# Fewer idle matmuls, an earlier table load and an earlier signal in the norms between sub-layers

### What is the reference?

```python
def _rmsnorm(x, g):
    xf = x.astype(jnp.float32)
    y = xf * lax.rsqrt(jnp.mean(xf * xf, axis=-1, keepdims=True) + EPS)
    return (y * g.astype(jnp.float32)).astype(x.dtype)

def _pre(x, g, mod, k):
    return _rmsnorm(x, g) * (1.0 + mod[:, 3 * k + 1][:, None]) + mod[:, 3 * k][:, None]

def _post(x, y, g, mod, k, weight):
    return x + weight * mod[:, 3 * k + 2][:, None] * _rmsnorm(y, g)

# per layer, for the latent stream x; the same with other coefficients for the context stream xc
x = _post(x, _swiglu(_pre(x, g[0], mod_lat, 0), ffn1_gu[l], ffn1_down[l]), g[1], mod_lat, 0, 0.5)
h = _pre(x, g[2], mod_lat, 1) @ w_in[l]
...
x = _post(x, y, g[3], mod_lat, 1, 1.0)
x = _post(x, _swiglu(_pre(x, g[4], mod_lat, 2), ffn2_gu[l], ffn2_down[l]), g[5], mod_lat, 2, 0.5)
```

### What was edited?

The square sums of x are followed by three idle matmuls behind chunks 0 to 2, and by one behind chunks 3 to 6 (three before). A dummy square root on one column that nothing reads is put ahead of y's squares, in the FFN and in the mixer. The spread of the inverse root signals a semaphore of its own after the context's two blocks, and VectorE's first context operation waits for that one alone.

```diff
@@ make_norm, make_pre
+        N.ctx_nth = N.nth
@@ ffn_scalar and mix_scalar, ahead of the squares of y
+        load_root(act)
         for m in range(KC if N.tok0 else KC - 2):
             square_y(act, N, F, m)
@@
-    def spread_matmuls(pe, bank_ctx, bank_lat, tok0, columns):
+    def spread_matmuls(pe, bank_ctx, bank_lat, tok0, columns, done, done_ctx):
 
         for b in range(tok0 // 128, TOK // 128):
             bank, col = (bank_ctx, b * 128) if b < 2 else (bank_lat, b * 128 - CTX)
             ins = nc.tensor.matmul(ps[:, bank, col:col + 128], columns[:, b:b + 1].broadcast_to([128, 128]), ident[:],
                                    start=True, stop=True)
-        return ins
+            if b == 1:
+                ins.then_inc(done_ctx, 1)
+        ins.then_inc(done, 1)
@@ post_tensor
-        spread_matmuls(pe, 2, 3, N.tok0, rstd).then_inc(bc_y, 1)
+        spread_matmuls(pe, 2, 3, N.tok0, rstd, bc_y, bc_y_ctx)
@@ pre_tensor
             if N.after and m < KC - 1:
-                keep_clock(pe, 3)
+                keep_clock(pe, 3 if m < 3 else 1)
@@ pre_spread
-        spread_matmuls(pe, *N.banks, N.tok0, rstdX).then_inc(bc_x, 1)
+        spread_matmuls(pe, *N.banks, N.tok0, rstdX, bc_x, bc_x_ctx)
@@
+    def load_root(act):
+
+        nc.scalar.activation(rstd[:, 6:7], ones[:, 1:2], ACT.Sqrt)
@@ post_vector
-        dve.wait_ge(bc_y, N.nth + 1)
+        if N.tok0 == 0:
+            dve.wait_ge(bc_y_ctx, N.ctx_nth + 1)
         wait_back(dve, N)
         dsync(dve)
         for m in range(KC):
             for t0, t1, v in token_segments(N.tok0):
+                if m == 0 and v == LAT:
+                    dve.wait_ge(bc_y, N.nth + 1)
@@ pre_vector
-        dve.wait_ge(bc_x, N.nth + 1)
+        dve.wait_ge(bc_x if N.tok0 else bc_x_ctx, (N.nth if N.tok0 else N.ctx_nth) + 1)
         dsync(dve)
@@ pre_vector
             scaled(0, *c).then_inc(h_tmp_ctx, 1)
+            dve.wait_ge(bc_x, N.nth + 1)
             scaled(0, *l).then_inc(h_tmp, 1)
```

More of the change, by code:

```diff
@@ L262, in build @@
     rs_y = sem("rs_y")
-    bc_y = sem("bc_y")
+    bc_y, bc_y_ctx = sem("bc_y"), sem("bc_y_ctx")
     y_norm = sem("y_norm")
@@ L271, in build @@
     rs_x = sem("rs_x")
-    bc_x = sem("bc_x")
+    bc_x, bc_x_ctx = sem("bc_x"), sem("bc_x_ctx")
     h_tmp = sem("h_tmp")
```

### What did one profiled run look like?

One profiled execution on the slowest core, in us unless ns is written; L12 is line 12 of the kernel. 1 busy time (PEld: TensorE's weight loads), 2 busy tenths in 40 slices (PEclk: granted clock), 3 DMA queues, 4 the chain that ended last, 5 costly groups with the idle time before them and its releaser, 6 DMA issues.

```text
span 2709.3 us, 41131 instructions
## 1 busy us (share of the span) xinstructions
PE 2628.4 (97%) x17188; PEld 2452.7 (91%) x17188; DVE 1641.8 (61%) x2293; ACT 717.1 (26%) x1016; POOL 828.3 (31%) x1292
## 2 busy tenths in 40 slices
PE   6999999998999999999999999999999999999998
PEld 4999999998969899999999899999999868788886
DVE  5788878767563677667666733443334584544444
ACT  5221221213314322112112412122113414422222
POOL 1268877822140200000000248677552051000001
PEclk9999999999999999999999999999999999999999
DMA  9534544453464143443432322222223556233331
GB/s 332 148 110 161 158 142 138 152 181 121 125 182 141 40 132 114 133 127 117 134 124 86 90 83 84 92 87 91 92 94 140 166 158 187 71 94 98 97 94 63
DMA packets 340465, 337.19 MB, mean 124 GB/s; under 512 B 52528, under 2 KB 311224, under 8 KB 336696
## 3 DMA queue, kind: packets, MB, share of 16 engines
q1 hardware_dynamic: 279224, 204.07, 25.6%
q10 hardware_dynamic: 51840, 77.07, 8.5%
q0 software_dynamic: 9216, 53.42, 5.3%
HBM read 290.02 MB, written 44.50 MB: 123 GB/s over the span
## 4 chain that ended last, share of the span: by engine, by line
PE 87%; DVE 7%; ACT 2%; issue 2%; DMA 1%; POOL 1%; SPq 0%; DVEq 0%; ACTq 0%; POOLq 0%
PE ps L462 78%; PE ps L1617 2%; PE ps L1642 1%; POOL xT L1195 1%; DVE tmpN L1387 1%; DVE hL L1391 1%; PE ps L1237 1%; DMA adaW<-in_w_ada_dram 1%; PE ps L1584 1%; PE ps L1230 1%; PE ps L1215 1%; ACT wH L447 1%; PE ps L1631 1%; DMA xin<-in_x_dram 1%; PE ps L962 1%
## 5 line engine op out<-in xcount | busy, mean ns | idle before, releaser
L462 PE MATMUL ps<-hH,wH 128*128 128x384 f32 (+1 forms) x2928 | 1012.3, 346 | 6.2 <-DVE hL L1391 3.8
L462 PE MATMUL ps<-hH,wL 128*128 128x384 f32 (+1 forms) x2928 | 1004.2, 343 | 0.0
L462 PE MATMUL ps<-hL,wH 128*128 128x384 f32 (+1 forms) x2928 | 1003.9, 343 | 0.0
L454 DVE TENSOR_TENSOR wL<-raw,wH 128x1024 fp32r<-128x1024 f32 x300 | 389.7, 1311 | 476.2 <-ACT wH L447 474.8
L462 PEld LDWEIGHTS ps<-hH,wH 128*128 128x128 f32 x2928 | 549.5, 188 | 32.0 <-DVE hL L1391 6.2
L462 PEld LDWEIGHTS ps<-hH,wL 128*128 128x128 f32 x2928 | 549.6, 188 | 18.1
L462 PEld LDWEIGHTS ps<-hL,wH 128*128 128x128 f32 x2928 | 549.8, 188 | 17.8
L462 PE MATMUL ps<-midH,wH 128*128 128x384 f32 (+1 forms) x1232 | 424.1, 344 | 3.7 <-DVE yT L874 3.3
L447 ACT ACTIVATE wH<-raw 128x1024 fp32r<-128x1024 f32 x300 | 310.8, 1050 | 420.2 <-PE ps L462 405.2
L462 PE MATMUL ps<-midH,wL 128*128 128x384 f32 (+1 forms) x1232 | 421.5, 342 | 0.0
L462 PE MATMUL ps<-midL,wH 128*128 128x384 f32 (+1 forms) x1232 | 421.3, 342 | 0.0
(11 more groups left out here) (269 smaller groups left out, 2266.3 us busy)
## 6 DMA issues: line engine op xcount, KB each, us to landing
raw<-in_ffn_gu_dram SPq DMA_DIRECT2D x176, 512.0 KB, 3.8
adaW<-in_w_ada_dram ACTq DMA_DIRECT2D x40, 1536.0 KB, 6.9
raw<-in_ffn_down_dram SPq DMA_DIRECT2D x88, 512.0 KB, 3.7
x_d<-xT POOLq DMA_DIRECT2D x4, 3072.0 KB, 10.3
xT<-x_d POOLq DMA_DIRECT2D x4, 3072.0 KB, 10.9
W_d<-gW POOLq DMA_DIRECT2D x16, 512.0 KB, 3.7
VT_d<-gVT ACTq DMA_DIRECT2D x16, 512.0 KB, 3.0
raw<-in_w_in_dram SPq DMA_DIRECT2D x16, 512.0 KB, 4.7
```

The lines of the kernel that those rows point to most:

```text
L454: nc.vector.tensor_tensor(wL[:, n % SPLIT_SLOTS, :], raw[:, n % RAW_SLOTS, :], wH[:, n % SPLIT_SLOTS, :].bitcast(f32), ALU.subtract).then_ ...
L462: ins = nc.tensor.matmul(dst, a, b, start=first and n == 0, stop=last and n == 3 * len(pairs) - 1)
```

### How long did it take before?

| | |
|---|---|
| time, median of 3 runs | 2712.27 us (2710.0 to 2714.1) |
| the profiled execution's own time | 2711.14 us |
| its span | 2709.3 us |
| TensorE matmuls, busy | 2628.4 us (97%) |
| VectorE, busy | 1641.8 us (61%) |
| GpSimd, busy | 828.3 us (31%) |
| ScalarE, busy | 717.1 us (26%) |
| chain that ended last | PE 87%, DVE 7%, ACT 2%, issue 2% |

### Faster or slower?

New time over old: 0.9949, so faster.

The changed kernel takes 2698.1 us (median of 5 runs, 2694.72 to 2699.14); the kernel before took 2710.88 us beside it (5 runs, 2709.46 to 2714.1). The two medians lie 12.8 us apart; the ratio taken from all the runs is 0.9949 with a 95% interval of 0.9937 to 0.9961, that is 13.8 us less (10.6 to 17.1). The forecast was 2697.5 us.

The account below looks back on a forecast made before the run. The chain of waits runs 87% through TensorE, but savings in the six norms between sub-layers ("seams") should count in full: 2.5, 3.2 and 9.7 us sum to 15.4, taken as 14.8, giving 2697.5 us, range 2692 to 2705.

Parts of the forecast that it names:

- The table load: In six seams, the root's table load moves into ScalarE's idle time; only 0.42 us of 1.28 won each, 2.5 us.
- The context's early signal: Four seams with context, two norms each: VectorE scales the first context chunk during the spread, 0.4 us each, 3.2 us.
- The idle matmuls: Late square-sum passes, one idle matmul (0.29 us) for three (0.86): 1.85 us in each of four seams, 2.3 in fifth, 9.7.
- The sum: All three places in the seams together: 15.4 us worked out, 14.8 us taken.
- a discount taken for one reason: Behind the seams, a little may be lost to weights or transfers, so 14.8 us is taken instead of 15.4.
- The way to the other side: Behind five seams, fewer idle matmuls halve the granted clock: 40 us on top of the 15 won, 2737 us; slower 0.03.

### Why was the prediction right?

**The main cause.** Three idle matmuls after each square sum of x stood on the chain: a pass of the square sums took TensorE 0.46 + 0.86 = 1.32 us, while ScalarE delivers a square every 0.88 us, so a queue of passes had built up when the last square came. With one matmul behind the late passes a pass takes 0.46 + 0.42 = 0.88 us and the queue is gone: in the first seam the eighth square sum starts 0.09 us behind the last square instead of 1.82. That part alone took the kernel from 2711.5 to 2704.0 us (ratio 0.9974, 0.9964 to 0.9983), and by its trace the five seams are 8.7 us shorter with it (1.74, 1.77, 1.69, 1.74 and 1.78).

**The table load: right, also in its size.** The step was that only what outlasts the column sums is won, 0.42 us of the 1.28 us load, in each of six seams. With the load alone moved ahead, the root came 2.03 us after the last addition to y instead of 2.43, and the first five seams were 0.39 to 0.42 us shorter each. The time of that kernel, 2709.6 against 2711.5 us, does not tell this from nothing by itself (ratio 0.9992, 0.9982 to 1.0001); its trace does. The rest of the load had run beside the column sums all along. The Trainium skill, page "ScalarE: Activation LUTs", section "What ACT_TABLE_LOAD costs", gives about 1283 ns for the load and about 1380 ns more for a drain at each switch. The trace agrees with the first (1.28 us in all six seams) and not with the second: before the change the load of the first seam started at 646.31, 0.03 us after ScalarE's last square, and the root at 647.60, 0.01 us after the load's end (646.31 + 1.28); with the load moved ahead alone, the dummy root starts 0.01 us after the load.

**The context's early signal: right.** The step was that VectorE's first context operation of 0.39 us fits under the spread's latent part, once in each norm of the four seams with context. With that alone, the first four seams were 0.78 to 0.82 us shorter for two norms each, and the time was 2708.8 against 2711.5 us (ratio 0.9990, 0.9981 to 0.9999). Not foreseen: in the two norms of y that have no context, after the change VectorE began to scale y later behind the spread. In the fifth seam the spread ends at 2298.09 + 1.17 = 2299.26 and VectorE starts at 2299.40, a gap of 0.14 us where it was 0.03 us (2309.04 to 2309.07); the chain shows VectorE's queue at the moved wait in it. It costs some 0.1 us in each of the two last seams.

**The idle matmuls: the mechanism right, two sizes too large.** The step was that one matmul costs a third of three, 0.29 us; it costs 0.42, as the other two had added only 0.44 together. In the first four seams that changes little, since 0.46 + 0.42 = 0.88 us is just ScalarE's pace: 1.73 us each by the trace of the change (the eighth square sum came 2.54 us earlier after the last addition, 0.81 of it from the steps ahead), where 1.85 was forecast. In the fifth seam, where the chain stays on TensorE, it was 4 x 0.44 = 1.76 us where 2.3 was forecast. In the fifth the last square was there 1.0 us before the eighth square sum, so the 0.42 us is the matmul's own cost and no wait for ScalarE. Together about 8.7 us where 9.7 was forecast.

**The sum.** 15.4 us was worked out, and 14.8 forecast with a little off for weights or transfers behind the seams. The six seams are 14.3 us shorter (2.93, 2.95, 2.87, 2.94, 2.09 and 0.5), the two profiled spans 12.0 us apart, and the timed difference is 13.8 us (10.6 to 17.1). No loss to weights or transfers was found in the traces; the sum was too large by the two sizes above (1.0 us) and the wait in the last seams (0.2 us). The profiled pair differs by a further 2.3 us between the seams, the balance of three stretches that ran at about half the clock in one execution and in full in the other: near 88 us (after the change 1.82 us later), near 788 us (1.40 us quicker) and near 1471 us (1.56 us slower). So the forecast came as near as it did partly because a discount taken for one reason stood in for a mis-sized term.

**The way to the other side: not seen.** The fear was that fewer idle matmuls let the granted clock fall to half in or behind the seams. It was 1.00 in the windows over the first five seams after the change, and also with no idle matmul at all behind the late passes, a kernel that took 2696.4 us. There TensorE waited 0.34 to 0.39 us before a late pass of the first seam. Whether the idle matmuls behind the first three passes, or elsewhere in the seams, are needed was not tried.

### What carries over to other kernels?

Filler work that keeps an engine awake is free only where the engine would wait for longer than the filler takes: compare, pass by pass, the period of the filled engine (here 1.32 us) with that of its producer (0.88 us), and fill no further than the producer's period, instead of by a fixed count. What an early load or an early signal wins is not its own duration but the part by which it outlasts what ran beside it (0.4 of 1.28 us here). Where parts of a change act on successive steps of one chain, their gains can be summed step by step, and a seam's own length shows them (2.92 against 2.93 us) where the total time can't.

### What did the runs show of the hardware?

One idle matmul behind a square-sum pass cost 0.42 us on TensorE's chain and three cost 0.86, so the cost was not proportional to their number: the first cost 0.42 us and the two others 0.44 together.

Behind equal pauses of TensorE the granted clock differed between executions. Near 785 us TensorE waited 2.86 us before the change and after it, in work that is no part of a seam; then the kernel before was granted 0.50 of the clock (786 to 788 us) and the kernel after 1.00. Near 1470 us it waited 2.49 us in both; then the kernel after was granted 0.50 (1470 to 1472 us) and the kernel before 1.00 (1474 to 1476 us). The levels are 1.2 and 2.4 GHz.

Near 85 us the pauses were not equal: in the three executions with half the clock behind it TensorE waited 2.11 to 2.16 us, in the three with the full clock 1.78 to 1.94 us. The latter three had also been granted 0.50 to 0.70 of the clock from 36 to 39 us, where the others had 1.00; whether either has to do with it is not shown. With the half clock near 88 us the first seam's last addition came at 646.99 us (the changed kernel), 647.25 (idle matmuls alone) and 647.19 (context's signal alone); without it at 645.17 (before), 645.26 (table load alone) and 645.26 (no late idle matmul). One such stretch goes with 1.4 to 2.1 us, about as much as the smaller two parts of this change, so differences of that size are read from the seams and not from one execution's span.
